# A 64-column stationary for the partner tokens in a decoder step on eight cores

## What was changed

The stationary `xp` holds 64 of the other tokens per tile of the contraction (the 32 of the partner and the next 32 in the list) where it held 32; `paired` multiplies all 64, into PSUM partitions 0 to 63. Only rows 0 to 31 of the result are read, as before. To make room, the buffer `scratch` of the feed-forward moves into an overlay that is shared with earlier stages.

```diff
@@ buffers @@
-        xp = sb("xp", [P, KD, NP_])
+        xp = sb("xp", [P, KD, LO])
...
-        (ra, rb, rout), (PT, oT, s0), (b2, _) = overlay(
+        (ra, rb, rout), (PT, oT, s0), (b2, scratch) = overlay(
...
-            [("b2", [P, D], F32), ("b2_pad", [P, 8], F32)],
+            [("b2", [P, D], F32), ("scratch", [P, 4 * NO], F32)],
         )
-        scratch = sb("scratch", [P, 4 * NO])
@@ ScalarE, others_high @@
-                act.activation(xp[:, 8 * half:8 * half + 8], stage(half)[:, :, 0:NP_], ACT.Copy).then_inc(x_hi, 1)
+                act.activation(xp[:, 8 * half:8 * half + 8], stage(half)[:, :, 0:LO], ACT.Copy).then_inc(x_hi, 1)
@@ TensorE, paired @@
-                    pe.matmul(other[0:NP_], xp[:, kt + t], w[:, t], **flags)
+                    pe.matmul(other[0:LO], xp[:, kt + t], w[:, t], **flags)
                     mm = pe.matmul(out[LO:M], actT[:, kt + t, 0:NO], w[:, t], **flags)
```

## The program it belongs to

```python
h = x @ w_in                      # (tokens, 2048) @ (2048, PROJ_W): q, k, v of two mixers, gates
qa, ka, va, qb, kb, vb, ga, gb = split(h); rope(qa, ka, qb, kb)
o_a = windowed attention (window 128, sinks)
o_b = combine of three dilated attentions, groups (128,1), (512,4), (2048,16)
mix = (sigmoid(ga) * (o_a @ w_branch_a) + sigmoid(gb) * (o_b @ w_branch_b)) @ w_out
h = layer_norm(ALPHA * x + mix)
u = square(relu(h @ w_ff1 + b_ff1));  y = layer_norm(ALPHA * h + u @ w_ff2 + b_ff2)
```

## Where the time went without the edit

| what | value |
|---|---|
| median time | 832.28 us |
| time of the profiled execution | 834.96 us |
| its span, slowest core (core 2) | 833.2 us |
| spans of the eight cores | 821.9 to 833.2 us |
| TensorE busy | 630.8 us, 76% |
| VectorE, ScalarE, GpSimd busy | 117.2, 87.5, 21.5 us |
| transfers | 262.59 MB, mean 315 GB/s |
| chain that ended last | weight transfers 65%, TensorE 28% |

### One profiled run, no edit

The page is one execution under the profiler, slowest core; times in us unless marked ns, Lnnn a source line. Parts: engine busy times, 40 slices in busy tenths (PEclk is TensorE's granted clock), DMA queues, the critical chain, the costliest instruction groups (busy, mean ns, idle before and its releaser), DMA issues.

```text
span 833.2 us, 6544 instructions; the slowest of 8 cores (821.9 to 833.2 us)
## 1 busy us (share of the span) xinstructions
PE 630.8 (76%) x2764; PEld 219.4 (26%) x2764; DVE 117.2 (14%) x214; ACT 87.5 (11%) x159; POOL 21.5 (3%) x63
## 2 busy tenths in 40 slices
PE   4589889999997999678778776666666667666664
PEld 1356245212132443122122222212112112111121
DVE  0335035104013210120120000000000000000004
ACT  0322123000022141110100000000000000000000
POOL 5000000000020000000000000000000000000000
PEclk9899999999999999997989999999999999999998
DMA  9998999999879999999999999999999999999991
GB/s 265 343 306 168 302 238 333 335 341 295 312 227 326 342 337 337 345 331 319 343 345 347 324 340 347 344 332 339 337 345 339 332 340 343 337 341 336 330 324 40
DMA packets 35845, 262.59 MB, mean 315 GB/s; under 512 B 4304, under 2 KB 4336, under 8 KB 5504
## 3 DMA queue, kind: packets, MB, share of 16 engines
q1 hardware_dynamic: 34472, 247.87, 88.6%
q0 software_dynamic: 1344, 14.30, 7.2%
HBM read 261.30 MB, written 7.73 MB: 323 GB/s over the span
## 4 chain that ended last, share of the span: by engine, by line
DMA 68%; PE 28%; DVE 2%; ACT 1%; SPq 0%; issue 0%; DVEq 0%; ACTq 0%
DMA s_raw<-in_w_dram 65%; PE psum L835 14%; PE psum L847 4%; PE psum L846 4%; DMA s_raw<-in_x_oth_dram 3%; PE psum L860 2%; PE psum L861 2%; PE psum L866 2%; PE psum L910 0%; ACT s_whi L508 0%; DVE s_xn L813 0%; DVE s_r L809 0%; SPq L264 0%; DVE s_wlo L754 0%; PE psum L1063 0%
## 5 line engine op out<-in xcount | busy, mean ns | idle before, releaser
L835 PE MATMUL psum<-s_raw,s_actT 128*40 128x512 f32 (+2 forms) x1088 | 265.8, 616 | 104.2 <-DMA s_raw<-in_w_dram 94.7
L835 PE MATMUL psum<-s_raw,s_uT 128*64 128x512 f32 (+1 forms) x512 | 125.0, 606 | 56.7 <-DMA s_raw<-in_w_dram 55.6
L835 PEld LDWEIGHTS psum<-s_raw,s_actT 128*40 128x40 f32 (+1 forms) x1088 | 74.4, 131 | 267.3 <-issue 142.9
L835 PEld LDWEIGHTS psum<-s_raw,s_uT 128*64 128x64 f32 (+1 forms) x512 | 30.8, 127 | 136.5 <-issue 133.6
L737 DVE TENSOR_TENSOR s_scratch<-psum,s_vecs 128x160 f32<-128x160 f32 x16 | 5.2, 325 | 363.3 <-PE psum L1080 363.3
L487 ACT ACTIVATE s_ue<-psum 104x512 f32<-104x512 f32 x16 | 9.6, 597 | 364.9 <-PE psum L835 364.9
L835 PE MATMUL psum<-s_raw,s_mT 128*40 128x512 f32 x128 | 33.5, 652 | 13.3 <-DMA s_raw<-in_w_dram 13.1
L860 PE MATMUL psum<-s_whi,s_xol 128*112 128x512 f32 (+1 forms) x96 | 33.8, 366 | 2.2 <-ACT s_whi L508 2.2
L847 PE MATMUL psum<-s_raw,s_actT 128*40 128x512 f32 x64 | 33.7, 608 | 0.0
L846 PE MATMUL psum<-s_raw,s_xp 128*32 128x512 f32 x64 | 33.5, 605 | 0.0
L861 PE MATMUL psum<-s_whi,s_xoh 128*112 128x512 f32 (+1 forms) x96 | 32.9, 356 | 0.0
(11 more groups left out here) (192 smaller groups left out, 283.6 us busy)
## 6 DMA issues: line engine op xcount, KB each, us to landing
s_raw<-in_w_dram SPq DMA_DIRECT2D x233, 1024.0 KB, 29.3
s_kvc<-in_kT_b_dram POOLq DMA_DIRECT2D x1, 2304.0 KB, 19.9
s_kvc<-in_v_b_dram POOLq DMA_DIRECT2D x1, 2304.0 KB, 15.9
out_keep_b_dram<-in_cache_b_dram POOLq DMA_DIRECT2D x1, 2016.0 KB, 17.9
s_raw<-in_x_oth_dram SPq DMA_DIRECT2D x2, 896.0 KB, 24.9
s_raw<-in_w_dram SPq DMA_DIRECT2D x2, 512.0 KB, 27.0
out_keep_b_dram<-in_cache_b_dram POOLq DMA_DIRECT2D x1, 480.0 KB, 9.2
s_xs<-in_x_own_dram SPq DMA_DIRECT2D x1, 320.0 KB, 3.0
```

Source lines behind the costliest of these rows:

```text
L835: mm = pe.matmul(out[low:low + x.shape[-1], 0:cols], x, w[:, t], start=first and t < 2, stop=last and t >= tiles - 2)
```

## Forecast, written ahead of the run

Weight transfers were taken to bound the kernel after the change, from 245 us on already before it; only their pauses before that, 9 to 10 us, come off 832.3, giving 822.5 us, range 817 to 829.

## Measured

Run time went down by 1.0%.

The changed kernel takes 823.42 us (median of 5 runs, 821.27 to 824.78) against 831.78 us for the kernel before; the ratio is 0.9899, 95% interval 0.9875 to 0.9923, so 6.4 to 10.4 us less. The spans of the eight cores run from 813.8 to 819.9 us; their mean is 816.6 us, and it was 826.6 us before.

A forecast was written before the change was run, and what follows sets the result against it.

The forecast's parts named there:

- The pair overlaps: K1 and V1 on TensorE: sixteen instructions take about 3.85 us instead of 7.8, removing 32 us over eight chunks.
- The wider copy: ScalarE at the start: copying 32 more columns adds under 1 us.
- the pauses of the transfers between 187 and 245 us: Weight transfers stopped by full raw buffers: 9.1 us by share, 10.4 us by bytes, the only time won.
- The rest of the TensorE time turns into waiting: TensorE before 245 us: work falls from 89.3 to about 58 us, about 22 us of gain become weight waits.
- The strongest way to a slower outcome: Last 575 us: eight cores sharing memory lose 1.5% of rate, some 9 us; added transfer collisions leave 834 us.

## Afterwards

### Why the prediction was right

The main cause of the outcome: the two matmuls of a pair now overlap, and by that the change ends a stretch in which the weight transfers paused for want of free buffers. It gains about the time of these pauses, 8.4 us (831.78 to 823.42), not the 35 us that TensorE saves. The pair is the product of one weight tile with the partner core's tokens, 32 columns before and 64 now, and its product with the core's own 40; it occurs in two groups of four weight chunks each, the keys (K1) and, further on, the values (V1) of one dilated attention.

**The pair overlaps.** It was forecast that the 64- and 40-column products overlap as those of the other weight chunks do, 3.85 us for a chunk of sixteen instructions instead of 7.8. They do, and a little faster: two instructions, one of each product, start every 0.43 us, 3.4 us a chunk. The forecast took its pace from a feed-forward chunk, eight instructions in 1.92 us, which holds 0.2 us for the last instruction to finish. TensorE thus saves 8 x 4.4 = 35 us instead of the 32 forecast; that difference does not show in the time. The wider copy, put at under 1 us, takes ScalarE 1.2 us instead of 0.8. With the product put back to 32 columns and everything else left changed, the kernel took 830.15 us against 830.45 for the kernel before, and the two instructions of a product took 0.98 us again.

**What kept the pair apart was a difference of form, not the 32 columns as such.** Form means here up to 32 columns or 33 to 64, as far as the widths 32, 33, 40 and 64 were tried. With 33 partner columns beside the 40 own ones the pair started every 0.43 us and the kernel took 821.89 us. With 32 beside 32 (the own new tokens left out in these two groups) it started every 0.43 to 0.45 us and the kernel took 826.13 us against 835.48 for the kernel before, 0.9899 of it. Only 32 beside 40 ran one after the other. This goes with the Trainium skill, "TensorEngine Tiling (Array Packing)", Key Properties, which says that different tiles can run at the same time, but that a change of the tiling mode drains TensorE. The traces agree: 32 beside 40 columns never overlap, and 0.98 us for two instructions is 0.12 us more than 2 x 0.43, the pace at which instructions of one product follow each other within an overlapped pair. What the array does in these 0.12 us the traces do not show.

**Only the stop of the transfers is gained.** Weights stream through a ring of ten buffers of one chunk each, and a transfer can start only when TensorE has finished the chunk in its buffer. It was forecast that from 245 us on TensorE waits for weights anyway, so that only the pauses of the transfers between 187 and 245 us, with the ring full, could be won: 9.1 us by share, 10.4 us by bytes, 9 to 10 us in all. After the change the DMA share in these stretches is 1.00, 1.01 and 0.99 where it was 0.89, 0.82 and 0.85, and the kernel is 8.4 us faster (6.4 to 10.4); the mean of the eight spans fell by 9.9 us, from 826.6 to 816.6. The chain that ended last now runs on weight transfers from 159.83 us on instead of 244.75. So the size was right too, within the error of the measurement. That it came out so near is in part luck: the forecast took it from one core of one execution, and by the share of the same 57.6 us the eight cores paused between 6.9 and 13.8 us, 9.4 in the mean.

**The rest of the TensorE time turns into waiting.** About 22 us of TensorE's gain were forecast to become waits, with TensorE's work between 155.7 and 245 us down from 89.3 to about 58 us. This step missed in size: TensorE is busy 70.6 us there and idle 18.8. The stretch ends at the same time but holds a later part of the stream, with attention work that before came after 245 us, and its granted clock was 0.90 instead of 1.00. How the 12.6 us above the forecast divide between the two was not measured. The 70.6 us still fit into the time that the transfers need, so nothing follows for the total. With 64 columns in K1 alone, half of the saving, the kernel took 822.47 us (0.9906): TensorE waited 0.86 us for the first chunk of V1, so the ring was nearly empty, and in the 31 us of V1 it takes the roughly ten chunks that land (342 GB/s) while TensorE uses four of them, so the transfers pause hardly at all (share 0.98 from 201 to 233 us). With the partner product left out altogether, TensorE still less busy, it took 822.43 us (0.9909). Between half of the saving and more than all of it, the time doesn't move. That rules out that each microsecond of TensorE is worth the same, and agrees with a limit that is met as soon as the ring no longer fills.

**The transfers did not slow each other.** The strongest way to a slower outcome, 834 us, was that eight cores which no longer pause at different times lose 1.5% of their rate over the rest of the stream. Its sum did not close: 9 us lost against 9 to 10 gained gives 832 us, and nothing measured stood behind the other 2. Neither part came. From 245 to 800 us the slowest core got 337 GB/s before and 338 after. The window of the changed kernel, on the same core:

```profile
245.00:800.00 555.00, 416.48 (x1856) 134.17 (x1856) 44.97 (x107) 41.33 (x88) 2.09 (x4) 0.94 1.00 338
```

### What to carry to other kernels

In this kernel two matmuls on different columns of the array overlapped only if their forms were alike: 32 beside 40 columns ran apart, and 33 beside 40, 64 beside 40 and 32 beside 32 overlapped, so padding the narrow one beyond 32 columns more than halved the time of the pair (7.8 to 3.4 us for sixteen instructions) at no cost that the time shows. What that is worth is read not from TensorE's busy time but from the transfers: in a kernel that streams weights through a ring, a slow stretch costs only the time in which the ring is full, and the gain ends when that pause is gone. Count how many chunks land and how many are used in the slow stretch; as long as the difference is below the number of buffers that are free at its start, a faster TensorE should gain nothing there. Here some ten chunks land and four are used in each slow group: the first alone left the transfers at a share of 0.99, and the pauses came behind it and in the second.

### What had not been expected of the hardware

The changed kernel's slowest core (core 2) and its neighbour (core 3) ran a part of the feed-forward at a lower granted clock and lost nothing by it that can be measured. From 430 to 580 us both were at 0.81 while the other six cores of the same execution were at 0.99 or 1.00. Windows of core 0 and core 2 in this stretch:

```profile
430.00:580.00 150.00, 103.98 (x478) 33.32 (x474) 4.54 (x14) 3.58 (x6) 0.00 (x0) 1.00 1.00 339
430.00:580.00 150.00, 123.18 (x477) 39.67 (x473) 4.55 (x14) 3.58 (x6) 0.00 (x0) 0.81 1.00 339
```

Core 2 by stretches of 100 us:

```profile
400.00:500.00 100.00, 83.30 (x344) 30.35 (x344) 9.55 (x23) 3.28 (x6) 0.00 (x0) 0.82 0.99 340
500.00:600.00 100.00, 76.92 (x291) 21.40 (x289) 2.60 (x8) 2.39 (x4) 0.00 (x0) 0.84 1.00 340
600.00:700.00 100.00, 65.14 (x290) 19.11 (x288) 2.60 (x8) 2.39 (x4) 0.00 (x0) 1.00 1.00 341
```

At a clock of 0.81 a chunk of eight instructions takes 2.32 us instead of 1.92. Core 2 is busy 123 us in these 150 and core 0 104, yet the same number of instructions passes (477 and 478), as the transfers bring both 339 GB/s; the span of core 3 was 815.6 us, below the mean of the eight. It also means that TensorE's busy time of the whole execution fell only from 630.8 to 623.2 us though 35 us of work were saved: in this stretch alone the same core was busy 107.4 us before the change, 16 us less, at a clock of 0.99. Why two cores of eight were held at 0.81 is not shown.
